# Row gathers released from the scores, and look-up sums by four additions

## The chip, the cores and the metric

The kernel runs on one core of a Trainium2 chip. The metric is device time in microseconds: the median of three runs, and for the profile the time of the one execution that was recorded. The engines named here are TensorE (PE in the rows; PEld its weight loads), VectorE (DVE), ScalarE (ACT), GpSimd (POOL), and SyncE (SP), which only issues transfers. ScalarE and GpSimd issue transfers too.

## The reference

One layer of an encoder, applied to two sequences, A with 512 tokens and B with 256, width 1024: a mixer (differential attention beside an mLSTM), then a layer of product-key experts (PEER), a gated embedding, and norms. The change touches PEER:

```python
q = (xf @ wq).reshape(t, PEER_HEADS, 2, PEER_HALF)
s1 = jnp.einsum('thd,hkd->thk', q[:, :, 0], subkeys[:, 0])
s2 = jnp.einsum('thd,hkd->thk', q[:, :, 1], subkeys[:, 1])
v1, i1 = lax.top_k(s1, PEER_TOPK)
v2, i2 = lax.top_k(s2, PEER_TOPK)
cand = (v1[..., :, None] + v2[..., None, :]).reshape(t, PEER_HEADS, PEER_TOPK * PEER_TOPK)
sc, ci = lax.top_k(cand, PEER_TOPK)
e1 = jnp.take_along_axis(i1, ci // PEER_TOPK, axis=-1)
e2 = jnp.take_along_axis(i2, ci % PEER_TOPK, axis=-1)
...
a = jnp.einsum('td,tkd->tk', xb, u[ib])        # ib = e1 * 128 + e2
act = jax.nn.gelu(a, approximate=False) * gb   # gb = softmax of sc
return jnp.einsum('tk,tkd->td', act, v[ib])
```

Every token takes 8 heads x 16 = 128 of 16384 experts. `peer_u` and `peer_v` are the tables of the experts, 16384 rows of 1024 floats each.

## The kernel before, in words

Tokens stand in six tiles of 128, four of A and two of B. The program is written out by hand for each engine, and semaphores alone set the order between engines. B runs through the mixer and its queries first, then A. The experts of B's two tiles (search numbers 0 and 1) are computed sparsely: for each of the 128 slots a transfer gathers one row of `peer_u` for each token (128 rows of 4 KB), and VectorE takes its product with the token (a "dot", L1864); later the same with `peer_v` (L1879). The experts of A's four tiles (searches 2 to 5) are computed densely: TensorE multiplies the tokens with all of `peer_u`, 128 blocks one after another (the up products, L1064), then with all of `peer_v` (the down products, L1108), and a matrix of gates picks the experts that count.

**The order on VectorE.** `plan_mixing` and `plan_up` make lists of background steps, which VectorE takes at fixed points of its program (`background`): the sixteen sorts of a search ("keys"), its candidates ("cand", "best"), the look-up of the two key numbers ("look", L1813 to L1835), the softmax ("shift" up to L1841, "scale" up to L1848), and the dots. Search 0 is spread over A's convolutions, search 1 and 30 dots over A's query stage (`queries`, two steps and two dots for each of 16 heads), search 2 over the first ten up products, and searches 3 to 5 over the next three times 27.

**The look-up.** A comparison makes a tile `found` of 64 x 16 x 2 values in bf16 for each token, all zero but one 1 of each 16 (L1829); it is multiplied by the key numbers (L1834) and summed over the 16 (L1835). This is done twice in each of the six searches.

**The gathers.** GpSimd issues them in the order of the dots. Row r goes to a place that `PLACES` names (three places at first, six up to the row WIDE, then four, since up weights take over two), and `gather` waits only until the row that stood there has been used (`row_used`). In A's query stage there is a second wait: past the two rows that the first head uses, GpSimd waits for each head until ScalarE has copied that head's scores (`ps_copied`, L1325), then issues that head's rows. The weights of the stage come in four blocks of 2 MB, each for four heads; SyncE loads them (L550) as the block two before has been read.

**Around the stage.** ScalarE writes A's scores to memory head by head (L1329). When the last has landed, it loads search 2's scores back (`load_scores`, L1366); in its own order the softmax of search 1 comes before that:

```python
elif kind == "shift":
    act.wait_ge(best_ready, i + 1)
    a.activation(gate, bestv.rearrange("p a b -> p (a b)"), ACT.Exp).then_inc(gate_e, 1)
```

The same lines stand between the up products' GELUs (L1430) and casts of `peer_u` (L1358) for each later search. TensorE's up product n waits for VectorE's second half of the split of block n (L1754) and for the GELU of product n-2. TensorE's gate matrices (L1076) wait for VectorE's tables (L1951, L1956).

Of the kernel before, what the change touches and what calls it, by code (L numbers as in the profile page):

```python
# [21 lines left out]
ALU = mybir.AluOpType  # L22
ACT = mybir.ActivationFunctionType
AX = mybir.AxisListType
# [12 lines left out]
PH = 8  # L37
K16 = 16
NSLOT = PH * K16
# [21 lines left out]
NS = 2  # L61
# [61 lines left out]
def plan_mixing():  # L123

    search, second = SEARCH_FIRST[:], SECOND[:]
    dots = DOTS[:]
    at = {}
    for c in range(2 * H):
        at["conv", c] = take(search, 2)
    at["middle", 0] = take(dots, 6)  # L130
    for i in range(3 * TILES["A"]):
        at["slot", i] = take(dots, 2)
    for m in range(H * TILES["A"]):
        at["att", m] = take(dots, 1 if m % 2 and m > 2 else 0)
    for g in range(2 * TILES["A"]):
        if g < TILES["A"]:
            at["cat", g] = take(dots, 4 if g < 2 else 0)
        at["out", g] = take(dots, (2, 2, 2, 2, 4, 4, 2, 0)[g])
    for q in range(2 * PH):
        at["wq", q] = take(second, 2) + take(dots, 2 if q < 15 else 0)  # L140
    return at, dots


def dots_at(plan, points):
    return sum(1 for p in points for step in plan[p] if step[0] == "dot")
# [54 lines left out]
MIX_PLAN, LEFT = plan_mixing()  # L200
EARLY = dots_at(MIX_PLAN, [("middle", 0)] + [("slot", i) for i in range(3 * TILES["A"])])
LATER = [("att", m) for m in range(H * TILES["A"])] + [("cat", t) for t in range(TILES["A"])] + [("out", g) for g in range(2 * TILES["A"])]
# [11 lines left out]
def hymba_layer(nc, x_a, x_b, pT_a, pT_b, norm_mix, w_in, gate_w, gate_b, conv_w, lambda_qk, attn_gain,  # L214
# [3 lines left out]
    with ctx:  # L218
# [3 lines left out]
        def sem(name):  # L222
            return ctx.enter_context(nc.semaphore(name))
# [16 lines left out]
        def halves(at, n, *dims):  # L240

            v = arena[:, at:at + n].bitcast(BF16)
            if len(dims) == 2:
                return v.rearrange("p (a b) -> p a b", a=dims[0])
            if len(dims) == 3:
                return v.rearrange("p (a b c) -> p a b c", a=dims[0], b=dims[1])
            return v
# [61 lines left out]
        found = halves(CAND_AT, NSLOT * K16 // 2, NSLOT // 2, K16, 2)  # L309
# [147 lines left out]
        Q = {s: {n: once[n] if n in ONCE else sem(f"{n}_{s}") for n in MIXER} for s in ORDER}  # L457
# [227 lines left out]
        def _(pool):  # L685
# [37 lines left out]
            def gather(r):  # L723
                place, free, _ = PLACES[r]
                i, k = divmod(r % (NS * NSLOT), NSLOT)
                if k == 0 and r < NS * NSLOT:
                    pool.wait_ge(idx_ready, i + 1)
                if free:
                    pool.wait_ge(row_used, free)
                g.indirect_dma_start(out=u_rows[place], out_offset=None, in_=peer_u if r < NS * NSLOT else peer_v,  # L730
                                     in_offset=bass.IndirectOffsetOnAxis(ap=idx[:, i, k:k + 1], axis=0),
                                     ).then_inc(row_ready[place], 16)
# [17 lines left out]
            sent = 6  # L750
# [8 lines left out]
                gather(r)  # L759
            pool.wait_ge(Q["A"]["num_done"], H * TILES["A"])  # L760
            pool.wait_ge(Q["A"]["bc_done"], ONCE["bc_done"] + H)
            done = EARLY + dots_at(MIX_PLAN, LATER)
            for r in range(EARLY, done + 2):
                gather(r)
            sent = done + 2
            for q in range(2 * PH):
                pool.wait_ge(Q["A"]["ps_copied"], q + 1)
                done += dots_at(MIX_PLAN, [("wq", q)])
                while sent < done + 2:
                    gather(sent)  # L770
                    sent += 1
            for r in range(sent, 2 * NS * NSLOT):
                gather(r)


# [730 lines left out]
        def _(dve):  # L1506
            v = nc.vector
            steps = [0]

            def link(ins):  # L1510

                steps[0] += 1
                ins.then_inc(dve_step, 1)
                dve.wait_ge(dve_step, steps[0])
# [273 lines left out]
            def background(plan):  # L1788

                for kind, i, k in plan:  # L1790
# [21 lines left out]
                    elif kind == "look":  # L1812
                        half, e = ((0, e1), (1, e2))[k // 2]  # L1813
                        if k % 2 == 0:
                            c = bestc.rearrange("p a b -> p (a b)")
                            if half == 0:
                                link(v.tensor_scalar(rank_u, c, 4, None, ALU.logical_shift_right))
                                link(v.tensor_copy(rank, rank_u))
                                link(v.tensor_scalar(rank_u, c, 2, None, ALU.logical_shift_right))
                                link(v.tensor_copy(e2, rank_u))  # L1820
                                link(v.scalar_tensor_tensor(rank, e2, 12.0, rank, ALU.subtract, ALU.max))
                            else:
                                v.tensor_copy(e2, c)
                                link(v.tensor_scalar(gate, rank, 4.0, 48.0, ALU.mult, ALU.add))
                                link(v.scalar_tensor_tensor(gate, rank, 16.0, gate, ALU.mult, ALU.min))
                                link(v.tensor_tensor(rank, e2, gate, ALU.subtract))
                            link(v.tensor_copy(rank_b, rank))
                            pairs = rank_b.rearrange("p (s u) -> p s u", u=2)
                            link(v.tensor_tensor(found, pairs.unsqueeze(2).to_broadcast([P, NSLOT // 2, K16, 2]),  # L1829
                                                 iota16_pairs.unsqueeze(1).to_broadcast([P, NSLOT // 2, K16, 2]), ALU.is_equal))  # L1830
                        else:
                            per_head = found.rearrange("p (h j) r u -> p h j (r u)", h=PH)
                            keys = topb[:, :, half].rearrange("p h r u -> p h (r u)")
                            link(v.tensor_tensor(per_head, per_head, keys.unsqueeze(2).to_broadcast([P, PH, K16 // 2, 2 * K16]), ALU.mult))  # L1834
                            link(v.tensor_reduce(e.rearrange("p (s u) -> p s u", u=2), found.rearrange("p s r u -> p s u r"), AX.X, ALU.add))  # L1835
                    elif kind == "shift":
                        if i < NS:
                            link(v.scalar_tensor_tensor(rank, e1, float(NK), e2, ALU.mult, ALU.add))
# [11 lines left out]
                    elif kind == "tables":  # L1850

                        dve.wait_ge(tab_trans, i + 1)
                        turned = ps[:, 6, 0:3 * P].rearrange("p (a j n) -> p a j n", a=3, n=TU)
                        v.tensor_copy(gT[:, :, 0], turned[:, 2]).then_inc(tab_done, 1)
                        v.tensor_copy(eT.rearrange("p j a n -> p a j n"), turned[:, 0:2]).then_inc(tab_done, 1)
                        dve.wait_ge(tab_done, i * 3 + 2)
                        v.tensor_tensor(gT[:, :, 1], turned[:, 2], gT[:, :, 0], ALU.subtract).then_inc(tab_done, 1)
                        dve.wait_ge(tab_done, i * 3 + 3)
                    elif kind == "dot":
                        r = NSLOT * i + k  # L1860
                        place, _, uses = PLACES[r]
                        dve.wait_ge(row_ready[place], 16 * uses)
                        x = u_rows[place]
                        v.tensor_tensor_reduce(x, x, xn[:, i], 1.0, 0.0, ALU.mult, ALU.add, dots[:, i, k:k + 1]).then_inc(row_used, 1)  # L1864
                        if k == NSLOT - 1:
                            dve.wait_ge(row_used, r + 1)
                            v.memset(rz[:, 0], 0.0).then_inc(dots_done, 1)
                    elif kind == "coef":
                        dve.wait_ge(coef_gelu, i + 1)
                        v.tensor_tensor(coef[:, i], coef[:, i], gate_of[:, i], ALU.mult).then_inc(coef_done, 1)  # L1870
                    elif kind == "row":
                        r = NSLOT * i + k
                        place, _, uses = PLACES[NS * NSLOT + r]
                        dve.wait_ge(row_ready[place], 16 * uses)
                        if k == 0:
                            dve.wait_ge(coef_done, i + 1)
                        dve.wait_ge(row_used, NS * NSLOT + r)
                        x = X[:, 4 + i]
                        v.scalar_tensor_tensor(x, u_rows[place], coef[:, i, k:k + 1], x, ALU.mult, ALU.add).then_inc(row_used, 1)  # L1879
# [4 lines left out]
            def fill(point, n):  # L1884
                background(MIX_PLAN[point, n])
# [188 lines left out]
```

## Time and profile before

| | |
|---|---|
| runs | 2319.96, 2321.6, 2322.71 us; median 2321.6 |
| profiled execution | 2323.34 us, span 2321.6 us |
| TensorE busy | 2134.7 us (92%) |
| VectorE busy | 1862.1 us (80%) |
| ScalarE busy | 838.8 us (36%) |
| GpSimd busy | 770.3 us (33%) |
| chain that ended last | VectorE 39%, TensorE 38%, DMA 13% |
| moved | 650.68 MB, 280 GB/s on the mean |

The span goes from the first to the last instruction; what the profiled execution takes beyond it lies before and behind. Busy shares are means over stages that have different limits: B's mixer up to about 283 us, A's mixer to about 600, A's queries to 715, the up products to about 1500, the down products to 2183, and the rest. Which engine is waited for has to be read stage by stage. An engine's idle time is put down to what ended it last.

### The profile page before, as it was taken

How to read it: one execution, taken by the hardware profiler on the slowest of the kernel's cores; microseconds unless marked ns; L12 is line 12 of the kernel's file. 1: busy time of each engine (PE TensorE's matmuls, PEld its weight loads, DVE VectorE, ACT ScalarE, POOL GpSimd, SP SyncE). 2: the span in 40 equal slices, each digit the busy share in tenths (PEclk: the TensorE clock that was granted, in tenths of full speed). 3: DMA queues.
4: the chain of work that ended last, by engine and by line, in shares of the span. 5: the costliest groups of instructions: out<-in, count | busy, mean ns of one | idle time of the engine just before them, and what ended most of it. 6: DMA issues, size and time to landing. Idle time of an engine off the chain costs nothing.

```text
span 2321.6 us, 28831 instructions
## 1 busy us (share of the span) xinstructions
PE 2134.7 (92%) x10744; PEld 1074.8 (46%) x10744; DVE 1862.1 (80%) x3479; ACT 838.8 (36%) x1245; POOL 770.3 (33%) x601
## 2 busy tenths in 40 slices
PE   6777998988897999899999999789999999999897
PEld 5345744545453455454454454334444444444443
DVE  6765595688679799999999978688999888888373
ACT  6444213244223344444444444332232333223203
POOL 0000103223232033333433445445445444455150
PEclk9888999998899999999999999989999999999998
DMA  8754525554696478878888899999999999998271
GB/s 304 290 184 136 219 95 186 182 194 143 228 328 205 163 255 317 320 286 321 291 282 313 314 384 356 382 385 366 367 387 389 390 389 387 381 370 327 95 237 62
DMA packets 241260, 650.68 MB, mean 280 GB/s; under 512 B 19040, under 2 KB 93152, under 8 KB 226656
## 3 DMA queue, kind: packets, MB, share of 16 engines
q1 hardware_dynamic: 136976, 302.76, 36.2%
q0 software_dynamic: 74240, 269.52, 31.9%
q10 hardware_dynamic: 29904, 76.56, 8.4%
q8 instruction: 86, 1.41, 0.2%
q14 instruction: 54, 0.44, 0.1%
HBM read 546.00 MB, written 102.76 MB: 279 GB/s over the span
## 4 chain that ended last, share of the span: by engine, by line
DVE 39%; PE 38%; DMA 13%; issue 5%; ACT 3%; POOL 3%; DVEq 0%; ACTq 0%; SPq 0%; POOLq 0%
PE ps L1108 24%; DVE arena L1864 8%; PE ps L811 7%; DMA arena<-peer_u,pk 6%; DMA arena<-peer_v,pk 5%; DVE arena L1754 4%; DVE arena L1956 3%; DVE arena L1951 3%; POOL arena L730 2%; PE ps L793 2%; DVE pk L1786 2%; DVE pk L1783 2%; DVE arena L1596 2%; DVE pk L1785 1%; DVE arena L1784 1%
## 5 line engine op out<-in xcount | busy, mean ns | idle before, releaser
L1064 PE MATMUL ps<-arena 128*128 128x512 bf16 x3072 | 683.9, 383 | 23.5 <-DVE arena L1754 18.1
L1108 PE MATMUL ps<-arena 128*128 128x512 bf16 x3072 | 665.9, 380 | 16.7 <-DVE arena L1983 16.7
L730 POOL DMA_INDIRECT arena<-peer_u,pk x256 | 370.3, 1447 | 746.1 <-DVE pk L1864 563.7
L730 POOL DMA_INDIRECT arena<-peer_v,pk x256 | 368.2, 1438 | 427.3 <-DVE arena L1879 396.6
L1108 PEld LDWEIGHTS ps<-arena 128*128 128x128 bf16 x3072 | 300.9, 98 | 381.7 <-issue 19.9
L1064 PEld LDWEIGHTS ps<-arena 128*128 128x128 bf16 x3072 | 299.7, 98 | 379.4 <-DVE arena L1754 26.2
L811 PE MATMUL ps<-arena 128*128 128x512 bf16 (+1 forms) x2160 | 438.8, 360 | 10.9 <-ACT arena L1197 3.1
L1879 DVE SCALAR_TENSOR_TENSOR arena<-arena,pk 128x1024 f32<-128x1024 f32 x256 | 328.4, 1283 | 78.8 <-DMA arena<-peer_v,pk 69.9
L1864 DVE CUSTOM_DVE_ANT_0 arena<-arena 128x1024 f32<-128x1024 f32 x256 | 306.5, 1218 | 75.7 <-DMA arena<-peer_u,pk 75.0
L811 PEld LDWEIGHTS ps<-arena 128*128 128x128 bf16 x2160 | 214.6, 100 | 211.8 <-issue 32.2
L1468 ACT ACTIVATE arena<-arena 128x1024 bf16<-128x1024 f32 x128 | 134.6, 1054 | 430.0 <-PE ps L1108 237.8
L1430 ACT ACTIVATE arena<-ps 128x512 f32<-128x512 f32 x128 | 76.4, 597 | 328.7 <-PE ps L1064 291.7
L1754 DVE TENSOR_TENSOR arena<-arena 128x1024 bf16<-128x1024 f32 x128 | 156.0, 1220 | 8.2 <-ACT arena L1358 8.1
L1988 DVE TENSOR_TENSOR arena<-arena 128x1024 bf16<-128x1024 f32 x128 | 155.8, 1219 | 0.0
L1358 ACT ACTIVATE arena<-arena 128x1024 bf16<-128x1024 f32 x128 | 135.5, 1060 | 35.7 <-ACT arena L1430 25.1
L1441 ACT ACTIVATE arena<-ps 128x512 f32<-128x512 f32 x128 | 125.9, 1089 | 44.8 <-PE ps L1076 42.0
L793 PE MATMUL ps<-arena 128*128 128x512 f32 (+1 forms) x400 | 127.5, 474 | 1.4 <-ACT arena L1184 1.4
L1983 DVE TENSOR_TENSOR arena<-arena 128x512 bf16<-128x512 f32 x128 | 87.9, 687 | 23.7 <-ACT arena L1473 22.2
L793 PEld LDWEIGHTS ps<-arena 128*128 128x128 f32 x400 | 67.5, 199 | 58.5 <-issue 56.4
L1978 DVE TENSOR_TENSOR arena<-arena 128x512 f32<-128x512 f32 x128 | 87.5, 685 | 0.0
L1076 PE MATMUL ps<-arena 128*128 128x128 bf16 x1024 | 71.6, 222 | 16.5 <-DVE arena L1956 16.5
L1473 ACT ACTIVATE arena<-arena 128x512 bf16<-128x512 f32 x128 | 78.5, 614 | 20.9 <-DVE arena L1978 20.8
(181 smaller groups left out, 1642.9 us busy)
## 6 DMA issues: line engine op xcount, KB each, us to landing
arena<-uT SPq DMA_DIRECT2D x128, 512.0 KB, 5.5
arena<-peer_v SPq DMA_DIRECT2D x64, 1024.0 KB, 15.7
scr_gelu<-arena ACTq DMA_DIRECT2D x128, 256.0 KB, 5.2
scr_gates<-arena ACTq DMA_DIRECT2D x16, 2048.0 KB, 11.8
arena<-scr_gelu SPq DMA_DIRECT2D x64, 512.0 KB, 11.2
arena<-scr_gates SPq DMA_DIRECT2D x32, 1024.0 KB, 16.0
scr_w<-arena SPq DMA_DIRECT2D x13, 2048.0 KB, 11.9
arena<-scr_w SPq DMA_DIRECT2D x13, 2048.0 KB, 10.0
```

The source lines that it names most:

```text
L730: g.indirect_dma_start(out=u_rows[place], out_offset=None, in_=peer_u if r < NS * NSLOT else peer_v, in_offset=bass.IndirectOffsetOnAxis(a ...
L793: mm = nc.tensor.matmul(out, lhs(c), rhs(c), start=(c == 0), stop=(c == n - 1))
L811: mm = nc.tensor.matmul(out, lhs(a, c), rhs(b, c), start=(c == 0 and a + b == 0), stop=(c == DC - 1 and a == 1))
L1064: mm = nc.tensor.matmul(ps[:, n % 2, :], w[n % 4][:, c, :], x[:, c, :], start=(c == 0 and w is uh and x is xh), stop=(c == DC - 1 and w is ...
L1108: mm = nc.tensor.matmul(ps[:, 2 * t + half, :], abf[b][:, pa, k, t * P:(t + 1) * P], vbf[b][:, pv, k, half * 512:half * 512 + 512], start= ...
L1358: a.activation(uh[n % 4], uf[:, n % 4].rearrange("p (c n) -> p c n", c=DC), ACT.Copy).then_inc(uh_done, 1)
L1441: ins = a.activation(gst[p % 2][:, :, at:at + 4].rearrange("p k t -> p t k"), ps[:, 2 + 2 * (u % 2) + b, :].rearrange("p (t k) -> p t k", ...
L1468: a.activation(vbf[b][:, 0, k], vf[b][:, k], ACT.Copy).then_inc(vh_done, 1)
L1754: v.tensor_tensor(ul[n % 4], x, uh[n % 4], ALU.subtract).then_inc(u_split, 1)
L1864: v.tensor_tensor_reduce(x, x, xn[:, i], 1.0, 0.0, ALU.mult, ALU.add, dots[:, i, k:k + 1]).then_inc(row_used, 1)
L1879: v.scalar_tensor_tensor(x, u_rows[place], coef[:, i, k:k + 1], x, ALU.mult, ALU.add).then_inc(row_used, 1)
L1988: v.tensor_tensor(vbf[b][:, 1, k], vf[b][:, k], vbf[b][:, 0, k], ALU.subtract).then_inc(vl_done, 1)
```

## The change

In A's query stage GpSimd no longer waits for score copies: after the rows of the mixer's slots it issues all further rows in one loop, each when its place is free. And the sum over the 16 in the look-up is taken by four additions, of 8, 4, 2 and 1 of 16 parts, in place of one reduction.

```diff
-            done = EARLY + dots_at(MIX_PLAN, LATER)
-            for r in range(EARLY, done + 2):
-                gather(r)
-            sent = done + 2
-            for q in range(2 * PH):
-                pool.wait_ge(Q["A"]["ps_copied"], q + 1)
-                done += dots_at(MIX_PLAN, [("wq", q)])
-                while sent < done + 2:
-                    gather(sent)
-                    sent += 1
-            for r in range(sent, 2 * NS * NSLOT):
+            for r in range(EARLY, 2 * NS * NSLOT):
                 gather(r)
...
-                            link(v.tensor_reduce(e.rearrange("p (s u) -> p s u", u=2), found.rearrange("p s r u -> p s u r"), AX.X, ALU.add))
+                            for r in (8, 4, 2):
+                                link(v.tensor_tensor(found[:, :, 0:r], found[:, :, 0:r], found[:, :, r:2 * r], ALU.add))
+                            link(v.tensor_tensor(e.rearrange("p (s u) -> p s u", u=2), found[:, :, 0], found[:, :, 1], ALU.add))
```

`link` makes VectorE wait for the end of the instruction before it goes on. Lines behind the first edit stand 10 higher in the changed file, those behind the second 8 (L1834 is L1824 there, L1864 is L1856).

GpSimd's gathers from the end of A's mixer slots on, with the semaphores that each waits for (`ps_copied_A` counts the copied scores, `row_used` the rows used), before:

```order
L730 DMA arena<-peer_u,pk 128x1024 [waits bc_done,num_done_A]
L730 DMA arena<-peer_u,pk 128x1024 x2
L730 DMA arena<-peer_u,pk 128x1024 [waits row_used] x32
L730 DMA arena<-peer_u,pk 128x1024 [waits row_used,ps_copied_A]
L730 DMA arena<-peer_u,pk 128x1024 [waits row_used]
```

The last two rows then stand in turn, for one head after another. After the change, up to the gathers of `peer_v`:

```order
L730 DMA arena<-peer_u,pk 128x1024 [waits bc_done,num_done_A]
L730 DMA arena<-peer_u,pk 128x1024 x2
L730 DMA arena<-peer_u,pk 128x1024 [waits row_used] x95
L730 DMA arena<-peer_u,pk 128x1024 [waits row_used,idx_ready]
L730 DMA arena<-peer_u,pk 128x1024 [waits row_used] x127
L730 DMA arena<-peer_v,pk 128x1024 [waits row_used] x256
```

The gathers and their order are the same; the waits for `ps_copied_A` are gone.

VectorE at a look-up (the first, in A's convolutions), before:

```order
L1596 SCALAR_TENSOR_TENSOR arena<-arena,small 128x512 x4
L1834 TENSOR_TENSOR arena<-arena,pk 128x2048
L1835 TENSOR_REDUCE pk<-arena 128x128
L1823 CAST pk<-pk 128x128
L1824 TENSOR_SCALAR pk<-pk 128x128
```

And after:

```order
L1586 SCALAR_TENSOR_TENSOR arena<-arena,small 128x512 x4
L1824 TENSOR_TENSOR arena<-arena,pk 128x2048
L1826 TENSOR_TENSOR arena<-arena 128x64x16
L1826 TENSOR_TENSOR arena<-arena 128x64x8
L1826 TENSOR_TENSOR arena<-arena 128x64x4
L1827 TENSOR_TENSOR pk<-arena 128x128
L1813 CAST pk<-pk 128x128
```

One instruction became four, at the same place between the same neighbours.

## Rows read from the trace of the kernel before

**Rows 1.** Stretches in us: busy us (instructions) by engine, clock, DMA share, GB/s.

```profile
core 0: us, PE busy (x) PEld busy (x) DVE busy (x) ACT busy (x) POOL busy (x), PEclk, DMA share, GB/s
617.00:714.00 97.00, 97.00 (x502) 52.22 (x501) 70.89 (x245) 20.04 (x33) 29.10 (x28) 0.98 0.72 250
...
800.00:900.00 100.00, 100.00 (x569) 49.89 (x568) 90.67 (x226) 44.41 (x52) 29.14 (x19) 0.99 0.73 262
...
1100.00:1200.00 100.00, 95.24 (x552) 48.27 (x551) 97.48 (x206) 46.54 (x55) 38.02 (x22) 0.98 0.81 293
...
1300.00:1400.00 100.00, 97.03 (x568) 48.94 (x567) 78.30 (x104) 46.60 (x54) 47.09 (x33) 1.00 0.99 378
```

**Rows 2.** Waits between 560 and 730 us: us in total, times, longest.

```profile
DVE arena L1864 <- DMA arena<-peer_u,pk: 23.8, 9, 11.0
```

**Rows 3.** Timeline of GpSimd: start, us, engine, line, what [idle before, releaser].

```profile
629.79 0.94 POOL L730 DMA_INDIRECT arena<-peer_u,pk  x1 [30.06 <-ACT arena L1325]
```

**Rows 4.** Timeline of TensorE, first up products.

```profile
726.78 58.48 PE L1064 MATMUL ps<-arena 128*128 128x512 bf16 x264 [11.95 <-DVE arena L1754]
```

**Rows 5.** Timeline at the last scores; in the second row a transfer with its landing.

```profile
715.64 0.37 ACTq L1329 DMA_DIRECT2D scr_scores<-arena  x1
...
scr_scores<-arena ACTq DMA_DIRECT2D x1, 256.0 KB, 2.8
...
723.34 0.31 ACT L1375 ACTIVATE pk<-pk 128x128 f32<-128x128 f32 x1 [6.01 <-DVE pk L1841]
723.55 0.34 ACTq L1366 DMA_DIRECT2D arena<-scr_scores  x1
...
730.17 0.29 DVE L1782 MAX8 pk<-arena 128x8 f32<-128x128 f32 x1 [0.41 <-DMA arena<-scr_scores]
```

**Rows 6.** Timeline at the end of search 2.

```profile
792.45 0.31 ACT L1375 ACTIVATE pk<-pk 128x128 f32<-128x128 f32 x1 [10.00 <-DVE pk L1841]
...
795.76 4.85 PE L1064 MATMUL ps<-arena 128*128 128x512 bf16 x11 [4.49 <-ACT arena L1430]
```

**Rows 7.** Waits between 800 and 1300 us.

```profile
PE ps L1076 <- DVE arena L1956: 13.4, 6, 4.8
...
DVE arena L1754 <- ACT arena L1358: 5.7, 2, 4.9
PE ps L1084 <- DVE pk L1848: 5.7, 2, 3.9
```

**Rows 8.** Groups of VectorE's instructions: busy us, mean ns of one, idle before.

```profile
L1754 DVE TENSOR_TENSOR arena<-arena 128x1024 bf16<-128x1024 f32 x128 | 156.0, 1220 | 8.2 <-ACT arena L1358 8.1
...
L1835 DVE TENSOR_REDUCE pk<-arena 128x128 f32<-128x2048 bf16 x12 | 27.4, 2286 | 0.4
L1834 DVE TENSOR_TENSOR arena<-arena,pk 128x2048 bf16<-128x2048 bf16 x12 | 14.7, 1221 | 0.2
...
L1848 DVE TENSOR_TENSOR pk<-pk 128x128 f32<-128x128 f32 x6 | 1.8, 292 | 0.2
```

**Rows 9.** Chain of waits in A's convolutions, and TensorE's timeline behind it.

```profile
336.56 2.30 DVE pk L1835
...
350.42 9.85 PE L811 MATMUL ps<-arena 128*128 128x512 bf16 x37 [3.12 <-ACT arena L1197]
```

**Rows 10.** Start of the query stage: issues, landing, queues at 602-603 and 606-610 us.

```profile
601.48 63.29 SPq L550 DMA_DIRECT2D arena<-scr_w  x4
...
614.75 13.25 PE L811 MATMUL ps<-arena 128*128 128x512 bf16 x48 [1.42 <-DVE arena L1545]
...
arena<-scr_w SPq DMA_DIRECT2D x2, 2048.0 KB, 13.4
...
arena<-scr_w SPq DMA_DIRECT2D x1, 2048.0 KB, 15.5
...
q0 software_dynamic: 64, 0.22, 57.9%
q1 hardware_dynamic: 8, 0.07, 20.3%
...
q1 hardware_dynamic: 121, 1.69, 100.9%
```

## The prediction

> **What bounds the kernel now.** I began with the table of stretches, then read the timelines of the stage that the change touches, and last the waits further on. The reader is to see three things.
>
> First, in the query stage (about 614 to 715 us) TensorE has no gap: 97.00 busy of 97.00, while VectorE is busy for 70.89 [rows 1]. VectorE loses its time to row gathers that come late: 23.8 us in 9 waits, the longest 11.0 [rows 2], after GpSimd had stood for 30.06 us until the copy of a score block let it issue [rows 3]. Because of these waits VectorE comes late to the first split of peer_u, and TensorE waits 11.95 us for it at 726.78 [rows 4].
>
> Second, these 11.95 us aren't what the release of the gathers is worth. The next search (the third tile) needs its scores back from memory. ScalarE issues the last score write at 715.64; a write of this kind lands in 2.8 us, so the scores are there at 718.4. The load back is issued only at 723.55, because ScalarE first waits 6.01 us for VectorE's L1841 and its exponential; VectorE starts the search at 730.17, on that load [rows 5]. The search then runs on VectorE without a break up to L1841; ScalarE waits 10.00 us for it, holding back its GELUs, and TensorE goes on only at 795.76 after 4.49 us [rows 6]. So the restart at 795.76 hangs on the arrival of the scores, not on TensorE's start at 726.78.
>
> Third, from there to about 1300 us VectorE sets the pace: 97.48 and more of 100 busy in the later stretches, while TensorE is at 95 [rows 1] and waits for VectorE's tables, 13.4 us in 6 waits plus 5.7 in 2 [rows 7]. An instruction saved on VectorE there is time saved. 800 to 900 us speaks against it (TensorE 100.00, VectorE 90.67 [rows 1]), but what VectorE misses there lies before 809 us (its waits for the casts, 5.7 in 2 [rows 7], and for the transposes), and from then on it runs through.
>
> **The look-up sums.** Twelve reductions of 2048 elements at 2286 ns go [rows 8]. Each becomes four additions: 1024, 512 and 256 bf16 elements, and 128 that end in f32. The trace has no bf16 addition of these sizes, so I bound them. Nearest is the bf16 multiplication on the same tile, 2048 elements in 1221 ns; f32 operands take 1220 for 1024 and 292 for 128 [rows 8], which gives 1.036 ns an element and a fixed 159 ns; bf16 then comes to (1221-159)/2048 = 0.52 ns an element. At that rate: 690 + 424 + 292 + 292 = 1.70 us, and some 0.03 us more for each of the three added links: 1.79, a saving of 0.50 per look-up. At the f32 rate: 1220 + 689 + 424 + 292 + 90 = 2.72, a loss of 0.43. At best (the last addition at the bf16 rate too, links free) it saves 0.65. I take 0.50, since the multiplication works in place on this tile in bf16 too.
>
> The Trainium skill (VectorE: DVE Perf Modes, section on the TRN2 errata) speaks against the edit: each instruction from SBUF pays a fixed latency, so many small ones pay it many times. The trace has that term as the 159 ns above, paid four times instead of once: 0.48 us more against 0.98 us less for the elements; the sum holds it already. The same page (What auto-detection actually checks) grants two results a cycle only where every tensor is 16-bit with step 1; were the slices not taken as such, the sum would be the 2.72, which is the first rival.
>
> Where the twelve lie: two in the convolutions of the long sequence, where the first stands at 336.56 and VectorE's chain lets TensorE start only at 350.42 after 3.12 us of waiting [rows 9]: both count, 1.0 us. Two in the query stage: hidden, since VectorE will be early there. Two in the third tile's search, which is the chain to 795.76: 1.0 us. Six in the last three tiles, on the VectorE-bound stretch: 3.0 us, of which I take 2.9, because the wait of 0.4 us at one of these places is too short to give back its whole share.
>
> **The gathers.** Nothing is added or taken away in instructions or bytes. The first gather of the stage moves from 629.79 [rows 3] to about 600, when a place is free. Six places hold rows; two are already filled for the first head, so four gathers more go out between 600 and 607. VectorE is then through with the stage at 726.8 - 23.8 - 1.0 = 702; TensorE's end of the stage, ScalarE's last casts and the scores are late next. Gathers stand in GpSimd's queue alone, and nothing else is queued behind them.
>
> What this is worth: the score load can go at 718.5 instead of 723.55 [rows 5], 5.0 us, with the same landing (730.17 - 723.55 = 6.6 us); other work waits less: VectorE's splits and the scaling before the search end by about 723, before the load lands.
>
> What it may cost: the four gathers (4 x 128 rows x 4 KB = 2.1 MB) now run against the first weight block of the stage. It is issued at 601.48, the second right behind it; their median landing is 13.4 us and the second's 15.5, so the first's is 11.3: there at 612.8. TensorE starts at 614.75, held by VectorE and not by the block [rows 10], so 1.9 us are spare. At 1.69 MB in 4 us [rows 10] 2.1 MB are 5.0 us of all engines, so the block is late by 0 to 3.1 us. Where both run at once, gathers took 57.9% and the block's queue 20.3% [rows 10], which is near the upper end: I take 2.0. The whole stage and the last scores move by that. The query part is thus 5.0 - 2.0 = 3.0 us, with 1.9 and 5.0 as its ends.
>
> A rule of the Trainium skill (DMA: Bandwidth & Descriptors, Queues, rings and completion order) would put it at the other end: an engine turns from queue to queue by whole packets. The rows give 64 packets to gathers and 8 to the block in that microsecond, so here it doesn't bear the rule out. By it the delay would be near 0 and the time 2311.7.
>
> **Sum**, against the profiled execution's own 2323.34 us (span 2321.6 and 1.7 around it): 1.0 + 3.0 + 1.0 + 2.9 = 7.9, so 2315.4. The median of the runs, 2321.6, is 1.7 below the profiled one; 2321.6 - 7.9 = 2313.7. Behind 1303 us the gathers wait for VectorE's place in its order and so move with it; TensorE there has 97.03 of 100 us of work [rows 1], so neither of the two is held by something that stays, and I let all of it through.
>
> **Rivals.**
> 1. The additions run at one element a cycle. For: small slices with gaps between them have no row. Against: the multiplication with 32-element runs does 2048 in 1221 ns. Then ten look-ups on the chain lose 0.43 each: -4.3 + 3.0 = -1.3, so 2322.9.
> 2. The released gathers buy nothing, because the first weight block is 5 us late: 2321.6 - 4.9 = 2316.7. For: the 57.9%. Against: 3.1 us is all that 2.1 MB can take.
> 3. Slower: the gathers starve the weight loads of the whole stage. The third and fourth blocks have four heads' time, (714.83 - 614.75)/16 x 4 = 25.0 us [rows 4, 10] (714.83 is 726.78 less the wait of 11.95), and need 11.3 alone; above 55% for the gathers TensorE waits at both. At 65% each takes 32.3 and is 7.3 late: 3.1 + 14.6 = 17.7, so 5.0 - 17.7 + 4.9 = -7.8 and 2329.4. Against: VectorE uses two gathers a head, 1.05 MB in 6.25 us, 40% of the 0.42 MB/us.
> 4. The gain is taken back behind 1303 us. There DMA is at a share of 0.99 and VectorE falls to 78.30 of 100, waiting for rows [rows 1]; if bytes and not places set that stretch, TensorE's end moves by perhaps a third of the 7.9: 2319.0. For: the 0.99. Against: every transfer there waits for a step that itself moves.
>
> **How the numbers follow.** Forecast 0.66, with a range of its own of 2310.0 to 2317.0; rivals 1 to 4: 0.09, 0.11, 0.06, 0.08. A measurement here tells 0.2% (4.6 us) from no change, so the bounds are 2317.0 and 2326.2. Faster: 0.66 and two thirds of rival 2, 0.73. Slower: rival 3, 0.06. The rest, 0.21, within. For 8 in 10 I go from 2309.5 (additions at their best, no late block, give 1.3 + 5.0 + 1.3 + 3.9 = 11.5 and 2310.1) to 2319.5, which takes in rivals 2 and 4 and leaves 1 and 3 out.
>
> **What would show it.** Right: GpSimd's gathers follow one another from 600 us on without a 30 us gap; VectorE's waits for rows in the stage nearly vanish; TensorE goes from the last scores into the first product without 11.95 us of waiting, but then stands longer, about 7 us more, before the restart, which comes at about 791 instead of 795.76; the four additions add up to about 1.7 us. Wrong: a first product of the query stage later than 618; an addition of 1024 elements at 1.2 us; the restart unmoved, or moved by all 12 us (then the scores did not hold it); or a restart 5 us early and an end that isn't.

## The result, and the profile after

The changed kernel takes 2307.36 us in the median of six runs (2303.89 to 2313.15); the kernel before, timed beside it, takes 2322.15 (2318.97 to 2323.18). The ratio is 0.9941, with a 95% interval of 0.9927 to 0.9955: 13.7 us are gone, 10.4 to 17.0. The forecast was 2313.7 with a range from 2309.5 to 2319.5. So the direction was right and the gain 1.7 times as large as said, beyond the range. The profiled execution of the changed kernel took 2307.82 us (span 2306.1), 15.5 less than that of before. Line numbers behind the gather loop are ten lower than in the kernel before, those behind the additions eight.

The stretches, answering to [rows 1]: in the query stage TensorE still has no gap and VectorE gets more done (76.14 us for 70.89); around 1150 us VectorE still sets the pace, and behind 1300 the DMA share is what it was.

```profile
core 0: us, PE busy (x) PEld busy (x) DVE busy (x) ACT busy (x) POOL busy (x), PEclk, DMA share, GB/s
617.00:714.00 97.00, 97.00 (x513) 53.03 (x512) 76.14 (x248) 23.36 (x37) 34.27 (x26) 1.00 0.78 266
...
1100.00:1200.00 100.00, 97.35 (x570) 49.16 (x569) 97.74 (x219) 48.05 (x57) 38.60 (x23) 1.00 0.82 294
1300.00:1400.00 100.00, 96.84 (x565) 48.47 (x564) 79.46 (x102) 46.49 (x56) 49.09 (x32) 1.00 0.98 367
```

GpSimd's gathers, answering to [rows 3]: they no longer stand for 30.06 us. Four go out in a row while the places are free, and the next one waits 13.67 us for VectorE, that is for a place.

```profile
597.81 1.16 POOL L730 DMA_INDIRECT arena<-peer_u,pk  x1 [0.30 <-issue]
612.64 1.68 POOL L730 DMA_INDIRECT arena<-peer_u,pk  x1 [13.67 <-DVE pk L1856]
```

VectorE's waits between 554 and 724 us, answering to [rows 2]: 23.8 us for rows have become 1.5, and what is late next is ScalarE's casts of the first blocks of peer_u, 18.3 us in 2 waits.

```profile
DVE arena L1744 <- ACT arena L1348: 18.3, 2, 10.6
...
DVE arena L1856 <- DMA arena<-peer_u,pk: 1.5, 4, 0.9
```

TensorE, answering to [rows 10], [rows 4] and [rows 6]. The stage starts behind a wait for the weight block; the first up product follows the last scores without a wait (11.95 before); then TensorE stands several times before the restart, 3.39 and 4.01 us in the last two, and the restart is 13.3 us earlier (795.76 before). Counted from the stage's first product it comes after 173.13 us instead of 181.01, 7.9 earlier.

```profile
609.30 13.01 PE L801 MATMUL ps<-arena 128*128 128x512 bf16 x48 [2.56 <-DMA arena<-scr_w]
```

```profile
708.98 26.06 PE L1054 MATMUL ps<-arena 128*128 128x512 bf16 x120
735.48 5.35 PE L1054 MATMUL ps<-arena 128*128 128x512 bf16 x24 [0.43 <-DVE arena L1744]
...
773.07 5.35 PE L1054 MATMUL ps<-arena 128*128 128x512 bf16 x24 [3.39 <-DVE arena L1744]
782.43 13.47 PE L1054 MATMUL ps<-arena 128*128 128x512 bf16 x48 [4.01 <-ACT arena L1420]
```

ScalarE at the last scores, the landing of their load, and VectorE's start on it, answering to [rows 5]: the load waits for the last score write alone, is issued 10.58 us earlier, and lands in 4.7 us instead of 6.5. The first of VectorE's two rows is its third split of peer_u; it matters in a later run.

```profile
709.95 0.37 ACTq L1319 DMA_DIRECT2D scr_scores<-arena  x1
...
712.97 0.34 ACTq L1356 DMA_DIRECT2D arena<-scr_scores  x1
```

```profile
arena<-scr_scores ACTq DMA_DIRECT2D x1, 1024.0 KB, 4.7
```

```profile
714.45 1.23 DVE L1744 TENSOR_TENSOR arena<-arena 128x1024 bf16<-128x1024 f32 x1 [7.74 <-ACT arena L1348]
...
717.81 0.29 DVE L1772 MAX8 pk<-arena 128x8 f32<-128x128 f32 x1 [1.38 <-DMA arena<-scr_scores]
```

The additions, answering to [rows 8], as groups of VectorE's instructions by shape: 692 + 425 + 293 + 293 = 1.70 us for the 2.29 of a reduction.

```profile
L1826 DVE TENSOR_TENSOR arena<-arena 128x1024 bf16<-128x1024 bf16 x12 | 8.3, 692 | 0.4
L1826 DVE TENSOR_TENSOR arena<-arena 128x512 bf16<-128x512 bf16 x12 | 5.1, 425 | 0.4
L1827 DVE TENSOR_TENSOR pk<-arena 128x128 f32<-128x128 bf16 x12 | 3.5, 293 | 0.4
L1826 DVE TENSOR_TENSOR arena<-arena 128x256 bf16<-128x256 bf16 x12 | 3.5, 293 | 0.4
```

The end of each search is read from ScalarE's exponential behind it, and this table cuts the 15.5 us of the two profiled executions at such points (the times in it are those of before; each gain is before less after):

```
stretch                                          before     after    gained   forecast
start to TensorE's row at 284.35                 284.35    281.46     2.89      0
on to its start behind the pause (350.42)         66.07     65.11     0.96      1.0
on to its row behind 96 matmuls (373.73)          23.31     21.63     1.68      0
on to the last transposes' end (613.34)          239.61    238.54     1.07      0
on to the issue of the score load                110.21    106.23     3.98      3.0
on to the start of search 2                        6.62      4.84     1.78      0
search 2, up to its exponential                   62.28     61.31     0.97      1.0
on to the exponential of search 5                497.12    494.49     2.63      2.9
on to the end of the span                       1032.03   1032.49    -0.46      0
```

### The profile page after: what moved, and what is told of

Read it like the earlier page. It is cut to its first block, busy times and chain, and to the rows that moved or that the text cites. A ratio compares the mean times of both kernels' runs of the same rounds, so it can differ in the third digit from the quotient of the medians.

```text
span 2306.1 us, 28851 instructions
## 1 busy us (share of the span) xinstructions
PE 2128.7 (92%) x10744; PEld 1071.0 (46%) x10744; DVE 1856.2 (80%) x3515; ACT 838.6 (36%) x1245; POOL 770.0 (33%) x601
## 4 chain that ended last, share of the span: by engine, by line
PE 48%; DVE 36%; DMA 9%; ACT 3%; issue 2%; POOL 2%; DVEq 0%; ACTq 0%; SPq 0%; POOLq 0%
PE ps L1098 29%; PE ps L801 11%; DVE arena L1856 7%; DMA arena<-peer_u,pk 5%; DVE arena L1744 5%; DVE arena L1948 3%; DVE arena L1943 3%; DMA arena<-peer_v,pk 3%; PE ps L783 2%; DVE pk L1776 2%; DVE arena L1586 2%; DVE pk L1773 2%; PE ps L1054 2%; POOL arena L730 1%; DVE pk L1775 1%
## 5 line engine op out<-in xcount | busy, mean ns | idle before, releaser
L730 POOL DMA_INDIRECT arena<-peer_u,pk x256 | 377.1, 1473 | 727.0 <-DVE pk L1856 608.2
L730 POOL DMA_INDIRECT arena<-peer_v,pk x256 | 361.2, 1411 | 433.3 <-DVE arena L1871 402.0
L1856 DVE CUSTOM_DVE_ANT_0 arena<-arena 128x1024 f32<-128x1024 f32 x256 | 306.0, 1217 | 52.2 <-DMA arena<-peer_u,pk 51.6
L1066 PE MATMUL ps<-arena 128*128 128x128 bf16 x1024 | 70.8, 221 | 15.1 <-DVE arena L1948 15.1
L1463 ACT ACTIVATE arena<-arena 128x512 bf16<-128x512 f32 x128 | 78.3, 613 | 15.1 <-DVE arena L1970 15.1
## 6 DMA issues: line engine op xcount, KB each, us to landing
arena<-peer_v SPq DMA_DIRECT2D x64, 1024.0 KB, 15.6
scr_gates<-arena ACTq DMA_DIRECT2D x16, 2048.0 KB, 11.7
```

## The experiments

Theory A is the prediction's account with the sizes of this table; the rivals differ from run to run. A difference in us is the ratio to the kernel before, timed in the same rounds, times 2322, with its 95% interval. The search is called by its number: 0 stands in A's convolutions, 1 in the query stage, 2 ends at the restart, 3 to 5 follow.

**The additions alone.** The kernel before, with this edit:

```
-link(v.tensor_reduce(e..., found..., AX.X, ALU.add))
+for r in (8, 4, 2):
+    link(v.tensor_tensor(found[:, :, 0:r], found[:, :, 0:r], found[:, :, r:2 * r], ALU.add))
+link(v.tensor_tensor(e..., found[:, :, 0], found[:, :, 1], ALU.add))
```

> The kernel before with the four additions in place of each of the twelve reductions; gathers still held for the scores. Theory A (the prediction's terms hold, and TensorE's clock at 350 us adds its part): 1.0 us in A's convolutions, 1.7 more because TensorE's pause there gets shorter than 3 us and its clock stays at 1.00, 1.0 in the third tile's search, 2.9 in the last three: 6.6 us below the kernel before. Without the clock part 4.9 us. Rival B (the additions carry the surplus of the whole change): about 10 us below. In the trace of A: the query stage keeps its 30 us gap on GpSimd and TensorE its wait of about 11 us at the first up product.

Measured: ratio 0.9959 (0.9942 to 0.9976), 9.5 us below (5.6 to 13.5). GpSimd's gap stays (30.73 us), TensorE still waits 9.1 us at the first up product, and the pause at 350 us is 2.13 us with 20.89 for the 96 matmuls behind it. The expected 6.6 lies within the interval, and so does rival B's 10. One thing I had not counted: in this kernel VectorE is still the late one in the query stage, so the look-ups of search 1 may count too, by their size another 1.0. No run shows that part by itself: the score load goes out 104.96 us after the stage's first product here, and 108.80 and 106.04 us after it in the two profiles of the kernel before.

**The release alone.** The changed kernel with that edit undone.

> The changed kernel with the old reductions: only the gathers are released. Theory A: the score load goes 5.0 us earlier and lands 1.8 us faster, the first weight block of the query stage is 2.5 us late: 4.3 us below the kernel before (3.0 with the landing that I had assumed). Rival B (the release is worth the 11.95 us that TensorE waited at the first up product, less the late block): 9 us or more below. Sum test: if the two parts don't lean on each other, this and the additions alone add up to the whole change, -13.7 us of 2322.

Measured: 0.9977 (0.9962 to 0.9991), 5.3 us below (2.1 to 8.8), by theory A; the time doesn't tell A's 4.3 from its 3.0, the trace does. A's late block didn't come: TensorE starts the stage behind 1.42 us of waiting for VectorE, as in [rows 10]. The two parts add up to 14.8 against 13.7 for the whole change. TensorE goes into the first up product without a wait here as well, which rival B would have paid with 9 us. The search starts 4.90 us after the issue of the load, as in the changed kernel, although all reductions are back:

```profile
724.18 0.29 DVE L1772 MAX8 pk<-arena 128x8 f32<-128x128 f32 x1 [1.44 <-DMA arena<-scr_scores]
```

So the quicker landing belongs to the release. The DMA queues while the load is under way point at the reason: first the kernel before, 723 to 731 us, then this one, 719 to 725 (packets, MB, share). The gathers' queue (q0) has 31.3% of the engines in the one and doesn't appear in the other, because there the gathers have all gone out. The load takes 6.5, 7.1 and 7.1 us in the three profiles with held gathers (the kernel before twice, the additions alone), and 4.7 or 4.8 in the six with released ones that leave the load in its place. No run puts gathers beside the load and changes nothing else.

```profile
q10 hardware_dynamic: 144, 1.05, 39.4%
q0 software_dynamic: 231, 0.82, 31.3%
q1 hardware_dynamic: 104, 0.41, 15.6%
```

```profile
q10 hardware_dynamic: 159, 1.08, 50.4%
q1 hardware_dynamic: 134, 0.50, 22.5%
```

**The gathers behind the first weight block.**

```
-for r in range(EARLY, 2 * NS * NSLOT):
+held = EARLY + dots_at(MIX_PLAN, LATER) + 2
+for r in range(EARLY, held):
+    gather(r)
+n = w_index("A", NIN + 2)
+pool.wait_ge(w_ready[n % 2], 16 * ((n - PER_SEQ) // 2 + 1))
+for r in range(held, 2 * NS * NSLOT):
     gather(r)
```

> The changed kernel, but gathers from the fifth of the stage on wait until the first weight block of the stage has landed. Theory A (the four early gathers make that block late): TensorE's wait of 2.56 us for the block at the stage's start falls to under 0.5 and the kernel is about 2.3 us faster than the changed one, 16.0 below the kernel before. Rival B (the block is late for another reason, or the time is taken back at the restart): the same as the changed kernel, 13.7 below.

Measured: 0.9935 (0.9913 to 0.9957), 15.1 us below, which doesn't tell A from B. In the trace the wait for the block goes, but VectorE's 1.42 us, as in [rows 10], take its place, which my "under 0.5" had forgotten:

```profile
607.63 12.66 PE L806 MATMUL ps<-arena 128*128 128x512 bf16 x48 [1.42 <-DVE arena L1540]
```

So the late block costs 2.56 - 1.42 = 1.14 us in the changed kernel. In the eight profiled kernels with the gathers released at once it costs 0 in two and 0.6 to 1.5 in the others, 0.7 in the mean.

**TensorE starts on the scores.** The changed kernel, with a wait ahead of the first up product:

```
+if n == 0:
+    pe.wait_ge(now_ready, 32)
 pe.wait_ge(u_split, n + 1)
```

> The changed kernel, but TensorE's first up product also waits until the third tile's scores have landed, about 8.7 us later than in the changed kernel. Theory A (the restart near 782 hangs on the scores, and TensorE's start near 709 has 8 to 10 us to spare): the restart stays within 1 us and the time within 2 us of the changed kernel, 12 to 14 us below the kernel before. Rival B (TensorE's start sets what follows): 8 us slower than the changed kernel, 5 below the kernel before.

Measured: 0.9934 (0.9911 to 0.9957), 15.3 us below: no loss, by A. The wait of 8.68 us that the edit puts in is nearly three quarters of the 11.95 that the change took away, and it replaces the later waits of the changed kernel, for 14 up products now run through:

```profile
719.48 75.31 PE L1056 MATMUL ps<-arena 128*128 128x512 bf16 x336 [8.68 <-DMA arena<-scr_scores]
794.95 5.34 PE L1056 MATMUL ps<-arena 128*128 128x512 bf16 x24
```

TensorE ends the fourteenth product at 794.79. In the changed kernel it ends it at 782.43 + 13.47 = 795.90, for after its waits the clock is low and two products take 13.47 us; behind them others take 10.52. So the late start has been made up by then. Search 2 ends at 780.82 here and at 779.12 there, with the load issued 1.72 later. So "the restart hangs on the scores" was a little too narrow: the search hangs on them, and TensorE's start has these 8.7 us to spare.

**The load later.** The changed kernel, with the score load behind the second GELU (and the waits for the score writes where they stood):

```
-load_scores(2)
 cast_u(2)
 ...
     gelu(n)
+    if n == 1:
+        load_scores(2)
```

> The changed kernel, but the load of the third tile's scores is issued behind the second GELU, about 7.5 us later; all else in place. Theory A (the restart hangs on the arrival of the scores): the search ends 7 to 8 us later, and the kernel is 7 us slower than the changed one, 6 to 7 below the kernel before. Rival B (something else ends last): within 2 us of the changed kernel.

Measured: 0.9969 (0.9956 to 0.9982), 7.2 us below, by A: of 13.7 us a delay takes 6.5. Counted from the stage's first product the load goes out 7.2 us later than in the changed kernel and search 2 ends 7.9 later; the load lands in 5.5 us, with a write of ScalarE's beside it and no gathers. VectorE stands 10.22 us for the scores:

```profile
728.65 0.29 DVE L1775 MAX8 pk<-arena 128x8 f32<-128x128 f32 x1 [10.22 <-DMA arena<-scr_scores]
```

**Reductions in the first search only.**

```
+if i > 0:
     (the four additions)
+else:
+    (the reduction)
```

> The changed kernel with the old reductions in the first search only (the one in A's convolutions). Theory A: TensorE's pause near 350 us is again about 3.1 us instead of 2.1, its clock falls in the microseconds behind it (0.5 to 0.8), and the 96 matmuls behind it take 22.6 us instead of 20.9; 1.0 + 1.7 = 2.7 us slower than the changed kernel, 11.0 below the kernel before. Rival B (the clock there is chance): pause longer by 1.0, matmuls 20.9 in the same time, 12.7 below the kernel before. The trace decides, since the difference of the times is within what they can tell.

Measured: 0.9950 (0.9930 to 0.9969), 11.6 us below; the trace shows A, a pause of 3.11 us and 22.54 us for the 96 matmuls.

```profile
350.90 22.54 PE L801 MATMUL ps<-arena 128*128 128x512 bf16 x96 [3.11 <-ACT arena L1187]
```

**The scores in two halves.** The experiments point here: the search hangs on its scores, and the first of them are in memory long before the last. The changed kernel, with this on ScalarE (shortened; `half_scores(0)` waits for the first eight score writes alone, and VectorE waits for the second half ahead of the ninth of its sixteen score blocks):

```
     if h >= 1:
         take_scores(h - 1)
     ...
+    if h == 2 * PH - 3 and s == "A":
+        for t in range(2 * PH):
+            background(MIX_PLAN["wq", t])
+        half_scores(0)
+        for n in range(2):
+            cast_u(n)
     if h == 2 * PH - 2 and s == "A":
-        for n in range(2):
+        for n in range(2, 4):
             cast_u(n)
 ...
 queries("A")
-for t in range(2 * PH):
-    background(MIX_PLAN["wq", t])
 ...
-load_scores(2)
-cast_u(2)
+half_scores(1)
 ...
-    if n + 3 < NK:
+    if 4 <= n + 3 < NK:
```

> The changed kernel with the third tile's scores loaded in two halves: the first eight heads already behind the thirteenth head of the query stage, with the exponential of the search before and the casts of the first four blocks of peer_u drawn forward to the thirteenth and fourteenth head; the second half where the whole load stood. Theory A (the restart hangs on the scores, and TensorE stands 9.9 us in all between its first up product and the restart): the search starts about 10 us earlier, TensorE's waits of 3.4 and 4.0 us go, the restart comes at about 773 to 775 instead of 782.4, and the kernel is 7 to 9 us faster than the changed one, 21 to 23 below the kernel before. Rival B (VectorE has no room before 718, or the ring of four blocks holds it back): the search ends where it did, no gain.

Measured: median 2295.40, ratio 0.9874 (0.9852 to 0.9896), 29.3 us below the kernel before (24.1 to 34.4) and, by the two ratios, some 15.6 below the changed kernel: by A, and more than A's 7 to 9. The stretch from 700 to 800 us, first in the changed kernel, then in this one, has the rest:

```profile
700.00:800.00 100.00, 90.09 (x412) 40.81 (x411) 72.47 (x250) 35.56 (x43) 0.00 (x0) 0.97 0.49 156
```

```profile
700.00:800.00 100.00, 100.00 (x490) 47.70 (x488) 84.30 (x285) 39.80 (x49) 2.93 (x2) 1.00 0.55 179
```

TensorE loses neither the 9.9 us of waits nor the clock that fell behind them (0.97 in the mean, and 13.47 us for 48 matmuls at the restart, against 10.52); the 490 matmuls recorded for 412 say the same. Search 2 ends 158.1 us after the start of the query stage instead of 169.8: 11.7 us less. The other 3.9 are within the interval. How much of this the halves bring is not shown, because the edit also moves the exponential and the casts of peer_u forward. In the changed kernel VectorE waited only 1.38 us for the scores themselves; ahead of that its third split waited 7.74 us for a cast that stands behind the load in ScalarE's order. So by that trace an earlier load without the earlier cast would have brought some 1.4 us; no run takes the two apart. A still earlier load was not tried; up to 800 us TensorE has no gap left for it.

**The halves and the block together.** Both edits.

> The kernel with the halved score load, and the gathers of the query stage from the fifth on behind the stage's first weight block. Theory A: the two gains add up: 8 us and 1.1 us (what the late block cost beyond VectorE's release in the profile) below the changed kernel, 22 to 24 below the kernel before. Rival B: the late block costs nothing that lasts, and the time is that of the kernel with the halved load alone.

Measured: median 2293.72, ratio 0.9871 (0.9850 to 0.9892), 30.0 us below: not to be told from the halves alone, as rival B said. The 0.7 us of the late block are below what these runs can tell. Its profiled execution (2302.62) was the slowest of four.

**Reductions in the last three searches only**, in the changed kernel and in the one with the halves (`if i < 3` ahead of the additions, the reduction otherwise), **and the kernel before again.**

> The changed kernel with the old reductions in the last three searches (six look-ups), additions in the others. Theory A (VectorE sets the pace from 780 to 1300 us, so an instruction saved there is time saved): from the exponential of the third search to the last one on ScalarE it takes 683.4 us, 2.9 more than the mean of 680.4 in the eight kernels with additions there (679.2 to 681.9), and the kernel is 2.9 us slower than the changed one, 10.8 below the kernel before. Rival B (TensorE's work hides it): 680 to 681, and the time of the changed kernel.

> The kernel with the halved score load, and the old reductions in the last three searches. Theory A: the same stretch takes 2.9 us more than in the kernel with the halved load (679.9): 682.8; the kernel is 26.4 below the kernel before. Rival B: 680 and no loss, 29 below.

> The kernel before once more, for a second profile of it: the stretch between the same two exponentials took 685.6 us in its first profile, and 680.9 in the kernel with released gathers and the old reductions, which differ in nothing there. If about 683.3 is usual with reductions, this one falls between the two; if the first was an outlier, it is near 681.

Measured: 0.9962 (0.9946 to 0.9977) and 0.9896 (0.9881 to 0.9910): 4.9 and 5.1 us slower than the same kernels with additions everywhere. Neither difference is sure by itself; both lean to A. The profiles are divided. From the first GELU of the coefficients (973.21 in the kernel before) to the end of search 4 it takes 151.98 and 151.99 us here, 151.98 to 152.04 in the three other profiles with reductions, and 151.00 to 151.06 in the eight with additions: VectorE sets the pace there, and two look-ups are worth 1.0 (0.92 to 1.04). From search 2's end to search 5's, 494.98 and 494.34 stand against a mean of 492.56 (491.35 to 494.49), 2.1 us. But by the last coefficients, at 1459 and 1448 us, it is gone: 680.01 and 679.72 from search 2's end, as in B. The second profile of the kernel before has 686.91 for that stretch and ends at 2328.2, so 685.6 was no outlier; why held gathers with reductions make it 5 us longer than the release alone (680.86), while held gathers with additions don't (681.30), stays open, and so does whether the 2.1 us reach the end.

## Why the prediction was wrong

**What stood.** Each step it named is there. The additions take 1.70 us. The two look-ups of search 0 let TensorE start 0.96 us sooner, those of search 2 shorten it by 0.97. The score load goes out 5.1 us earlier within the stage (from the stage's first product 103.67 us instead of 108.80), against 5.0; that they agree so well is in part luck, since the second profile of the kernel before has 106.04, which makes it 2.4. TensorE's 11.95 us were not what the release was worth: putting 8.68 of them back cost nothing. A load held back by 7.2 us cost 6.5. The restart moved by 13.3 us, which looks like the prediction's sign of being wrong ("all 12 us") and isn't: 5.45 of it lie ahead of the stage, and within it the restart moved by 7.9, the sum of 5.1 at the issue, 1.8 at the landing and 1.0 in the search. TensorE took 4.5 us more from its first up product to the restart, where some 7 were forecast.

**What failed: "with the same landing (730.17 - 723.55 = 6.6 us)".** The landing was taken as a constant of the transfer. By the runs it goes with what runs beside it, and the change itself moves that: the gathers had a third of the engines' time at 723 to 731 us, with the last two issued at 725.22 and 726.70; in the changed kernel the last was issued at 694.87. From issue to the start of the search 6.62 us became 4.84, on the path; it is 6.6 to 7.2 in the three profiles with held gathers and 4.8 to 4.9 in the six named above (5.6 where the load was moved). This is 1.8 us, and it could have been foreseen: the queues' shares that I read to price the first block were there to be read for the load's window too.

**What had no term: TensorE's clock.** The sum counts the pause at 350 us as 1.0 us shorter. Before, the granted clock behind it was 0.60 and 0.83 for 6 us (means over both levels, 2.4 GHz at 1.00 and 1.2 at 0.50); after, it was 1.00, and the 96 matmuls took 20.89 us instead of 22.58. First the kernel before, then the changed one, the matmuls behind the pause and the six microseconds from 350 on:

```profile
350.42 22.58 PE L811 MATMUL ps<-arena 128*128 128x512 bf16 x96 [3.12 <-ACT arena L1197]
```

```profile
346.57 20.89 PE L801 MATMUL ps<-arena 128*128 128x512 bf16 x96 [2.16 <-ACT arena L1187]
```

```profile
350.00:353.00 3.00, 2.58 (x7) 1.02 (x8) 2.89 (x4) 2.98 (x5) 2.35 (x3) 0.60 1.02 437
353.00:356.00 3.00, 3.00 (x12) 1.18 (x11) 0.82 (x4) 2.99 (x7) 0.94 (x1) 0.83 0.87 295
```

```profile
350.00:353.00 3.00, 3.00 (x15) 1.37 (x14) 0.04 (x1) 3.00 (x7) 0.09 (x1) 1.00 0.96 392
353.00:356.00 3.00, 3.00 (x16) 1.37 (x14) 2.96 (x5) 2.95 (x6) 1.47 (x1) 1.00 0.46 187
```

It is the change's doing, though not in every execution: with reductions in search 0 the clock fell in all four profiles (pauses of 3.09 to 3.12 us), with additions in one of nine (2.13 to 2.16 us). The price of the fall is 1.65 to 1.7 us each time.

**A size: the late first block.** I took 2.0 us, near the upper end, from the shares of one microsecond, 0.5 us behind the block's issue; it was 1.14 here and 0.7 in the mean of eight. The rule of the Trainium skill (DMA: Bandwidth & Descriptors, Queues, rings and completion order) that I set against it, turns by whole packets, stands for the other end, 0; the runs lie between the two and bear out neither.

**The balance.** Counted as they came, the change's own terms are 0.96 + 1.68 + 3.98 + 1.78 + 0.97 + 2.63 = 12.0 us, within the measured 10.4 to 17.0. Against the forecast's 7.9 that is 1.8 more for the landing, 1.7 for the clock, 1.0 for the issue (the block 0.9 of it) and 0.3 less for the six look-ups. By themselves the 12.0 would give 2321.6 - 12.0 = 2309.6, at the very edge of the range, so the last 2 us of the miss have no cause that a run shows. The other 3.5 of the profile's 15.5 lie where the two programs are the same (2.9 ahead of the first changed instruction), so I take them for the difference between one execution and another. The range was too narrow at its low end, since its 11.5 was the best case of the terms I had, with nothing for those I hadn't.

**The rivals.** The first fell with the additions' 692 ns, the second with a block that cost 1.1 and not 4.9; of the third there is no sign, TensorE has 97.00 of 97.00. The fourth, gain given back behind 1303 us, is seen only in small: 0.5 us in the table, and the 2.1 us of the late look-ups, of which the profiles lose sight by 1459 us while the times do not.

## What to carry to other kernels

Where a stage hangs on a transfer, price the issue and the landing apart, and read from the queues what will still run beside it once the change has moved the rest. A wait that goes can be worth more than its length where TensorE's clock fell behind it, so look at the granted clock in the microseconds behind each wait that a change shortens. When the removal of a long wait turns into many short ones, ask what the next stage is waiting for; here it was scores, most of which lay in memory already, and casts that stood behind them in an engine's order, and moving both forward brought some 15 us more.

## What had not been expected of the hardware

A pause of 2.1 us of TensorE mostly left the granted clock at 1.00, and one of 3.1 us never did, but not without exception: in the kernel with halves and block it fell behind 2.15 us as well, with the same loss.

```profile
349.10 22.58 PE L806 MATMUL ps<-arena 128*128 128x512 bf16 x96 [2.15 <-ACT arena L1192]
```

A load of 1 MB took 4.7 or 4.8 us with hardly more than the loads of peer_u beside it, 5.5 with a write of ScalarE's, and 6.5 to 7.1 where gathers had a third of the engines' time. What a search gains from a cheaper instruction on VectorE can be steady to 0.06 us in a stretch (151.00 to 151.06 against 151.98 to 152.04), while the whole execution of one kernel varies by several us.
